# A layer of linear recurrence, retention and routed experts: token lists fetched per block, and down-weight splits on GpSimd

## The chip, the cores and the metric

The kernel runs on one core of a Trainium2 chip. The metric is the device time of one execution in microseconds (us). The engines of the core are TensorE (PE in the profile; PEld is its weight load), VectorE (DVE), ScalarE (ACT), GpSimd (POOL) and SyncE (SP, which here only issues DMAs).

## The reference

One layer over 2048 latent tokens and 256 context tokens of width 1024. A norm, an input projection, two groups of mixer heads (a bidirectional gated recurrence and a bidirectional retention) and an output projection come first. What the change touches is the second half, a mixture of experts with 64 routed experts of width 256, top 6, and one shared expert:

```python
def swiglu(x, w_gate, w_up, w_down):
    return (jax.nn.silu(x @ w_gate) * (x @ w_up)) @ w_down

    # routed_experts: token/expert pairs sorted by expert, padded to blocks of 128
    def run_block(args):
        tok, gw, e = args
        return swiglu(x[tok], w1[e], w3[e], w2[e]).astype(F32) * gw[:, None]
    ...
    return jax.ops.segment_sum(y.reshape(P, D), tok_buf, num_segments=N)

    # reference
    x = x + g2 * moe(modulate(rmsnorm(x, norm_ffn[l]), sh2, sc2), *ffn_args)
    return rmsnorm(x, norm_final)
```

So each routed block takes 128 tokens of one expert, multiplies by the gate and up weights (1024 x 512) and the down weights (256 x 1024), scales each row by its gate and adds it to the token's row of the output. All data are float32.

## The kernel before

The kernel has four parts in a row: `front` and `mixer_out` (to about 1210 us of the profile), `experts` (to 2776 us) and `final`. The change is in `experts`.

*Blocks.* `experts` runs 16 blocks of the shared expert (block numbers k = 0 to 15, tokens in order) and then the routed blocks (k = 16 = NT and up), 136 of them for this input. Their expert numbers and starts are worked out on the chip into `blocks_row`, and each engine runs its own `step(k, par, r)` in a hardware loop over pairs of blocks; `par` is the parity that picks one of two buffers. Engines meet only through semaphores.

*One block.* TensorE multiplies in three products of float32r parts: x_hi w_hi, x_hi w_lo, x_lo w_hi. For that each operand is split: ScalarE writes the high part, VectorE the low part (raw minus high). In step k TensorE does the gate/up products of block k into `ps_h`, between them the transposes of the gated hidden state of block k-1 (`ps_ht`), then the transposes of the gathered tokens of block k+1 (`ps_x`, L2283), and last the down products of block k-1 into `ps_y` (L2289). ScalarE and VectorE make `h_exp_t_hi` (L2108) and `h_exp_t_lo` (`copy_ht`, L2163), the tanh and gated product, and `x_exp_t_hi`/`x_exp_t_lo` (L2102, L2157). VectorE's `weigh` (L2185) multiplies `ps_y` by the row's gate and a modulation row into `y[par]`.

*Weights.* Each expert's weights are six pieces of 128x1024 (four gate/up, two down) in a ring of two slots. SyncE loads a piece when VectorE has made the low part of the piece that it replaces. When block k is the first of an expert (`change`, which loads two expert numbers into registers), ScalarE and VectorE split the four gate/up pieces of the next expert in step k (`split`, L2143: two pieces ahead of `copy_ht`, one after it, the last behind `copy_xt`), and its two down pieces in step k+1 (`split_d`, L2148, ahead of `weigh`).

*Tokens in and out.* Before the experts start, `enlist` scatters pairs (token, gate) of 8 bytes into `list_d` in DRAM, one list per expert. During the shared blocks GpSimd gathers the lists of all blocks with two indirect DMAs, TensorE transposes them, and VectorE copies them into the SBUF tables `who` and `gate`, one column for each block. In the routed loop GpSimd's queue has, for step k: `gather(k+2)` (L2031 copies a column of `who` into `take`, L2033 gathers 128 rows of 4 KB), then `scatter(k-1)` (L2039 copies a column into `give`; L2043 adds `y` to `sum_d` in DRAM by an indirect DMA with accumulation). The order of the adds is kept by the semaphore `added`: each add waits until the one before it has landed. `add(k)` (L2014) is the same for a shared block, with a direct DMA. The queue runs strictly in this order:

```python
            def step(k, par, r):
                gather(k + 2, par, r + 1)
                if isinstance(k, int) and k == NT:
                    add(NT - 1)
                else:
                    scatter(k - 1, 1 - par)
```

`sum_d`, `y` and `xg` appear in the profile as `sum_d` and `w_shared_raw` (`xg` and `y` lie in the buffer of the raw shared weights).

## Time and profile before

| what | value |
|---|---|
| median of 3 runs | 2836.76 us (2834.81 to 2844.94) |
| the profiled execution, its own time | 2836.76 us |
| its span | 2835.0 us, 51166 instructions |
| TensorE busy | 2541.6 us (90%) |
| VectorE busy | 1733.6 us (61%) |
| ScalarE busy | 1014.7 us (36%) |
| GpSimd busy | 991.8 us (35%) |
| DMA | 641.38 MB, mean 226 GB/s over the span |

The span runs from the first to the last instruction. An engine's busy time leaves out register, branch and DMA-issuing instructions of its sequencer; a sequencer is shown with a q behind its name (DVEq, POOLq). GpSimd's DMA issues do count as its instructions, with the time in which it makes their descriptors, not that of the transfer. "Idle before" is what the engine stood still ahead of an instruction, with the one that released it.

### The profile page before, as it was taken

What the parts mean: (1) busy time and instruction counts of PE and PEld (TensorE: products, weight loads), DVE (VectorE), ACT (ScalarE), POOL (GpSimd) and SP (SyncE); (2) the same over time, 40 slices, a digit from 0 to 9 for tenths busy, and PEclk for the clock granted to TensorE, in tenths of its full rate; (3) what the DMA queues carried; (4) which work ended last, traced back from release to release, by engine and by line L of the source; (5) the groups of instructions that cost most, each with busy time, mean ns of one, the idle gap of its engine ahead of it and who ended that gap; (6) DMA issues with size and microseconds to landing.
All of it is one profiled execution on the core that took longest, in us unless ns stands there. A gap on an engine that the chain in (4) does not pass through costs nothing. (4 is left out here: it accounts for less than half of the span.)

```text
span 2835.0 us, 51166 instructions
## 1 busy us (share of the span) xinstructions
PE 2541.6 (90%) x11957; PEld 2031.0 (72%) x11958; DVE 1733.6 (61%) x2714; ACT 1014.7 (36%) x1615; POOL 991.8 (35%) x1006
## 2 busy tenths in 40 slices
PE   7999999999849889669999999999998999999990
PEld 4787777777638777558777777777776788777780
DVE  4664564574236666664775775775589745686643
ACT  3212444323212222132442453543356422454422
POOL 1210035602245665521233433433333333343334
PEclk9999999999969998889999999999999999999995
DMA  7865768574456555255897887997789966698757
GB/s 276 312 256 200 266 229 307 198 277 163 163 211 227 167 167 167 86 162 124 280 291 207 238 258 222 292 276 212 193 262 356 301 186 155 165 341 267 211 107 270
DMA packets 239095, 641.38 MB, mean 226 GB/s; under 512 B 24108, under 2 KB 37744, under 8 KB 223536
## 3 DMA queue, kind: packets, MB, share of 16 engines
q1 hardware_dynamic: 188736, 459.72, 45.4%
q0 software_dynamic: 50288, 180.75, 26.0%
q8 instruction: 40, 0.66, 0.1%
q14 instruction: 31, 0.25, 0.0%
HBM read 463.06 MB, written 177.33 MB: 226 GB/s over the span
## 5 line engine op out<-in xcount | busy, mean ns | idle before, releaser
L2043 POOL DMA_INDIRECT sum_d<-w_shared_raw,give x136 | 235.7, 1733 | 786.6 <-DVE w_shared_raw L2185 560.2
L2143 DVE TENSOR_TENSOR w_exp_lo<-w_exp,w_exp_hi (+1 forms) x256 | 307.5, 1221 | 86.2 <-ACT w_exp_hi L2082 68.8
L2289 PE MATMUL ps_h<-w_exp_hi,x_exp_t_hi 128*128 (+1 forms) x1216 | 315.2, 402 | 31.6 <-ACT w_exp_hi L2082 25.8
L2082 ACT ACTIVATE w_exp_hi<-w_exp (+1 forms) x256 | 260.8, 1056 | 191.6 <-DMA w_exp<-in_experts 106.6
L2289 PE MATMUL ps_h<-w_exp_hi,x_exp_t_lo 128*128 (+1 forms) x1216 | 321.7, 406 | 0.0
L2289 PE MATMUL ps_h<-w_exp_lo,x_exp_t_hi 128*128 (+1 forms) x1216 | 311.1, 398 | 0.0
L2289 PEld LDWEIGHTS ps_h<-w_exp_hi,x_exp_t_hi 128*128 128x128 f32 x1216 | 229.2, 190 | 93.8 <-ACT w_exp_hi L2082 21.3
L1134 PE MATMUL ps_p<-wa_hi,hx_split 128*128 128x512 f32 x1088 | 278.0, 401 | 4.3 <-DVE kvqg_out L100 3.3
L2289 PEld LDWEIGHTS ps_h<-w_exp_lo,x_exp_t_hi 128*128 128x128 f32 x1216 | 230.3, 189 | 56.5
L2108 ACT ACTIVATE h_exp_t_hi<-ps_ht 128x256 fp32r<-128x256 f32 x152 | 58.1, 383 | 531.3 <-PE ps_ht L2298 510.7
L2289 PEld LDWEIGHTS ps_h<-w_exp_hi,x_exp_t_lo 128*128 128x128 f32 x1216 | 217.7, 189 | 41.4
L1134 PEld LDWEIGHTS ps_p<-wa_hi,hx_split 128*128 128x128 f32 x1088 | 204.9, 189 | 51.0 <-DVE kvqg_out L100 4.0
L2289 PE MATMUL ps_y<-w_exp_hi,h_exp_t_hi 128*128 (+1 forms) x608 | 205.9, 420 | 36.0 <-DVE h_exp_t_lo L2163 34.1
L2185 DVE SCALAR_TENSOR_TENSOR w_shared_raw<-ps_y,gate,g_row 128x512 f32<-128x512 f32 x272 | 191.1, 744 | 76.2 <-PE ps_y L2289 61.6
L2289 PE MATMUL ps_y<-w_exp_hi,h_exp_t_lo 128*128 (+1 forms) x608 | 192.6, 398 | 0.0
L2289 PE MATMUL ps_y<-w_exp_lo,h_exp_t_hi 128*128 (+1 forms) x608 | 192.3, 398 | 0.0
L2033 POOL DMA_INDIRECT w_shared_raw<-h_d,take x138 | 149.0, 1080 | 117.7 <-POOL take L2031 113.4
L2157 DVE TENSOR_TENSOR x_exp_t_lo<-ps_x,x_exp_t_hi 128x512 fp32r<-128x512 f32 x274 | 175.7, 683 | 16.5 <-ACT x_exp_t_hi L2102 16.2
L2163 DVE TENSOR_TENSOR h_exp_t_lo<-ps_ht,h_exp_t_hi 128x256 fp32r<-128x256 f32 x152 | 64.1, 422 | 177.4 <-ACT h_exp_t_hi L2108 168.9
L2283 PE MATMUL ps_x<-ident,w_shared_raw 128*128 128x128 f32 x1096 | 143.2, 273 | 31.1 <-DMA w_shared_raw<-h_d,take 31.0
L2283 PEld LDWEIGHTS ps_x<-ident,w_shared_raw 128*128 128x128 f32 x1096 | 125.7, 140 | 58.1 <-issue 42.7
L2102 ACT ACTIVATE x_exp_t_hi<-ps_x 128x512 fp32r<-128x512 f32 x274 | 148.5, 596 | 29.7 <-PE ps_x L2283 26.5
(276 smaller groups left out, 4396.4 us busy)
## 6 DMA issues: line engine op xcount, KB each, us to landing
w_exp<-in_experts SPq DMA_DIRECT2D x386, 512.0 KB
hx_split<-hx_d SPq DMA_DIRECT2D x54, 1024.0 KB, 6.0
rec_m<-rec_d SPq DMA_DIRECT2D x16, 1536.0 KB, 7.5
hx_d<-hx_split SPq DMA_DIRECT2D x18, 1024.0 KB, 7.0
wm_rest<-in_w_mod_rest POOLq DMA_DIRECT2D x16, 1024.0 KB, 6.1
rec_d<-kvqg_out SPq DMA_DIRECT2D x48, 256.0 KB, 4.2
xt<-in_xt POOLq DMA_DIRECT2D x18, 512.0 KB, 8.8
rec_d<-kt_kvf_out SPq DMA_DIRECT2D x32, 256.0 KB, 4.9
```

Source lines behind the costliest of these rows:

```text
L1134: last = pe.matmul(ps_p[:, s % 2], hx0[:, at, x, k].bitcast(F32R), wa[w][:, k, p % 2 * HD:(p % 2 + 1) * HD].bitcast(F32R), start=(m + k == ...
L2033: pool.indirect_dma_start(xg[:, par], None, h2_d[:, :], bass.IndirectOffsetOnAxis(take[:, par:par + 1], 0)).then_inc(gathered[par], 16)
L2043: pool.indirect_dma_start(sum_d[:, :], bass.IndirectOffsetOnAxis(give[:, par:par + 1], 0), y[:, par], None, compute_op=ALU.add).then_inc(a ...
L2082: act.activation(w[0][:, piece(e, i)].bitcast(F32R), raw(e, i), ACT.Copy).then_inc(gu_hi, 1)
L2102: act.activation(x_t[0][:, par, b * 512:(b + 1) * 512].bitcast(F32R), ps_x[:, b], ACT.Copy).then_inc(xt_hi, 1)
L2108: act.activation(h_t[0][:, par].bitcast(F32R), ps_t[:, 0:D_EXP], ACT.Copy).then_inc(ht_hi, 1)
L2143: dve.tensor_tensor(w[1][:, piece(e, i)].bitcast(F32R), raw(e, i), w[0][:, piece(e, i)], ALU.subtract).then_inc(gu_lo, 1)
L2157: dve.tensor_tensor(x_t[1][:, par, c].bitcast(F32R), src, x_t[0][:, par, c], ALU.subtract).then_inc(xt_lo, 1)
L2163: dve.tensor_tensor(h_t[1][:, par].bitcast(F32R), ps_t[:, 0:D_EXP], h_t[0][:, par], ALU.subtract).then_inc(ht_lo, 1)
L2185: dve.scalar_tensor_tensor(y[:, par, c], ps_y[:, i], gate[:, bass.ds(k, 1)], g2[:, c], ALU.mult, ALU.mult).then_inc(y_done, 1)
L2283: last = pe.transpose(ps_x[:, b, j * P:(j + 1) * P], xg[:, par, c:c + P], ident[:])
L2289: last = pe.matmul(out, x[:, j * P:(j + 1) * P].bitcast(F32R), w_part[:, bass.ds(w_at + j * stride, 512)].bitcast(F32R), start=(start and ...
```

## The change

It does three things. (1) The tables `who` and `gate` and all that fills them go. In their place GpSimd fetches, for each block, the 1 KB of its (token, gate) pairs from `list_d` straight into `take[:, par]` (one block ahead of its gather) and again into `give[:, par]` (ahead of its scatter), by direct DMAs whose address comes from a register load (`slots`). VectorE takes the gate from `give` and waits for its landing. (2) The low parts of the down weights are made by GpSimd (`split` in its program) and not by VectorE (`split_d`); for that GpSimd works out `change(k-1)` in each step, and VectorE no longer does. (3) VectorE splits the third gate/up piece ahead of `copy_ht` and not behind it. In the shared stage GpSimd makes its first gathers after block 3's add and not after block 10's.

```diff
+        take = sb("take", [P, 2, 2], U32)
+        give = sb("give", [P, 2, 2], U32)
...
+        def slots(eng, k):
+            first = eng.value_load(blocks_row[0:1, 1, bass.ds(k, 1)], min_val=0, max_val=LIST * NE // P + TAIL - 1)
+            return list_d[bass.ds(first * P, P)]
...
 GpSimd:
+            def split(e, i):
+                pool.wait_ge(wd_hi, e * N_D + i - N_GU + 1)
+                pool.tensor_tensor(w[1][:, piece(e, i)].bitcast(F32R), raw(e, i), w[0][:, piece(e, i)],
+                                   ALU.subtract).then_inc(wd_lo, 1)
+            for i in range(N_GU, N_GU + N_D):
+                split(0, i)
...
             enlist(pool, R, NT - 2, 0, list_d)
+            for i in range(N_GU, N_GU + N_D):
+                split(1, i)
             add(0)
...
-            pool.wait_ge(block_row_done, 2)
-            for c in range(2):
-                pool.indirect_dma_start(lists[:, c]..., list_d..., block_row[:, c:c + 1]).then_inc(lists_loaded, 16)
+            table(pool)
+            def load_take(k, par, r):
+                if r is not None:
+                    pool.wait_ge(gathered[par], r * 16)
+                pool.dma_start(take[:, par], slots(pool, k)).then_inc(take_loaded[par], 16)
 
             def gather(k, par, r):
+                pool.wait_ge(take_loaded[par], (r + 1) * 16)
                 wait_apart(pool, xt_done, (k - (NT + 1)) * 2)
-                pool.tensor_copy(take[:, par:par + 1], who[:, bass.ds(k, 1)]).then_inc(take_set, 1)
-                wait_apart(pool, take_set, k - (NT - 1))
                 pool.indirect_dma_start(xg[:, par], None, h2_d[:, :],
-                                        bass.IndirectOffsetOnAxis(take[:, par:par + 1], 0)).then_inc(gathered[par], 16)
+                                        bass.IndirectOffsetOnAxis(take[:, par, 0:1], 0)).then_inc(gathered[par], 16)
+            load_take(NT, 0, None)
+            load_take(NT + 1, 1, None)
             pool.wait_ge(gu_lo, N_GU)
             gather(NT, 0, 0)
             gather(NT + 1, 1, 0)
-            for k in range(11, NT - 1):
+            load_take(NT + 2, 0, 1)
+            for k in range(4, NT - 1):
                 add(k)
 
             def step(k, par, r):
+                before = change(pool, k - 1) if not isinstance(k, int) or k > NT else None
                 gather(k + 2, par, r + 1)
+                load_take(k + 3, 1 - par, r + 1 + par)
+                if before is not None:
+                    at_change(pool, before, split, range(N_GU, N_GU + N_D))
+                wait(pool, added, (k - 1) * 16)
+                pool.dma_start(give[:, par], slots(pool, k)).then_inc(give_loaded[par], 16)
                 if isinstance(k, int) and k == NT:
                     add(NT - 1)
                 else:
                     scatter(k - 1, 1 - par)
 
+            def scatter(k, par):
+                wait(pool, added, k * 16)
+                wait_apart(pool, y_done, (k + 1) * 2)
+                pool.indirect_dma_start(sum_d[:, :], bass.IndirectOffsetOnAxis(give[:, par, 0:1], 0),
+                                        y[:, par], None, compute_op=ALU.add).then_inc(added, 16)
...
 VectorE:
-            def split_d(e, i):
...
+                dve.wait_ge(give_loaded[par], (r + 1) * 16)
                 wait(dve, added, (k - 1) * 16)
                 dve.wait_ge(d_done, k + 1)
-                    dve.scalar_tensor_tensor(y[:, par, c], ps_y[:, i], gate[:, bass.ds(k, 1)], g2[:, c],
+                    dve.scalar_tensor_tensor(y[:, par, c], ps_y[:, i], give[:, par, 1:2].bitcast(F32), g2[:, c],
...
                 here = change(dve, k)
-                before = change(dve, k - 1) if not isinstance(k, int) or k > 0 else None
-                at_change(dve, here, split, range(2))
+                at_change(dve, here, split, range(3))
                 if not isinstance(k, int) or k > 0:
                     copy_ht(k - 1, 1 - par)
-                at_change(dve, here, split, range(2, 3))
...
                 if not isinstance(k, int) or k > 0:
-                    wait(dve, d_done, k - 1)
-                    at_change(dve, before, split_d, range(N_GU, N_GU + N_D))
                     weigh(k - 1, 1 - par, ...)
...
-                if k == 8: (wait for the lists, copy)
-                if k == 10: (copies into who and gate)
...
 TensorE:
-                if k == 9: (four transposes of the lists)
```

## Rows read from the trace of the kernel before

**Rows 1.** busy us (count) per engine by stage, clock, DMA share, GB/s
```profile
1210.00:1385.00 175.00, 157.07 (x683) 125.51 (x684) 97.30 (x199) 49.80 (x88) 34.54 (x41) 0.94 0.62 164
...
1385.00:2776.00 1391.00, 1317.16 (x6207) 1051.38 (x6205) 941.58 (x1321) 601.79 (x912) 490.50 (x540) 1.00 0.82 241
```

**Rows 2.** same view: every block changes expert, then a quiet stretch
```profile
2090.00:2210.00 120.00, 104.45 (x485) 81.31 (x484) 107.76 (x132) 76.77 (x104) 45.57 (x42) 1.00 1.02 341
...
2410.00:2450.00 40.00, 40.00 (x194) 32.65 (x193) 16.91 (x30) 9.09 (x18) 12.06 (x16) 1.00 0.51 116
```

**Rows 3.** GpSimd's instructions, 1385 to 2780: busy, mean ns, idle before, releasers
```profile
L2043 POOL DMA_INDIRECT sum_d<-w_shared_raw,give x136 | 235.7, 1733 | 786.6 <-DVE w_shared_raw L2185 560.2 <-DMA sum_d<-w_shared_raw,give 209.3 <-issue 17.1
```

**Rows 4.** GpSimd's timeline, quiet stretch: start, us, instruction, idle before
```profile
2431.32 1.60 POOL L2043 DMA_INDIRECT sum_d<-w_shared_raw,give  x1 [5.68 <-DVE w_shared_raw L2185]
...
2432.35 0.77 POOL L2031 COPY take<-who 128x1 uint32 x1
...
2433.95 1.01 POOL L2033 DMA_INDIRECT w_shared_raw<-h_d,take  x1 [0.83 <-POOL take L2031]
...
2440.84 1.61 POOL L2043 DMA_INDIRECT sum_d<-w_shared_raw,give  x1 [5.68 <-DVE w_shared_raw L2185]
```

**Rows 5.** waits of TensorE, 1385 to 2780: total us, times, longest
```profile
PE ps_y L2289 <- DVE h_exp_t_lo L2163: 32.2, 39, 2.1
...
PE ps_x L2283 <- DMA w_shared_raw<-h_d,take: 31.0, 20, 2.6
```

**Rows 6.** GpSimd's timeline, end of the stage
```profile
2769.38 1.60 POOL L2043 DMA_INDIRECT sum_d<-w_shared_raw,give  x1 [5.68 <-DVE w_shared_raw L2185]
...
2776.57 1.58 POOL L2043 DMA_INDIRECT sum_d<-w_shared_raw,give  x1 [5.39 <-DMA sum_d<-w_shared_raw,give]
```

**Rows 7.** GpSimd's timeline while weights are loading
```profile
1674.53 1.60 POOL L2043 DMA_INDIRECT sum_d<-w_shared_raw,give  x1 [7.58 <-DVE w_shared_raw L2185]
...
1677.16 1.01 POOL L2033 DMA_INDIRECT w_shared_raw<-h_d,take  x1 [0.83 <-POOL take L2031]
...
1685.23 1.68 POOL L2043 DMA_INDIRECT sum_d<-w_shared_raw,give  x1 [6.86 <-DMA sum_d<-w_shared_raw,give]
...
1694.93 1.96 POOL L2043 DMA_INDIRECT sum_d<-w_shared_raw,give  x1 [5.78 <-DMA sum_d<-w_shared_raw,give]
```

**Rows 8.** TensorE's timeline: transposes of gathered tokens, loaded, then quiet
```profile
1686.45 1.09 PE L2283 MATMUL ps_x<-ident,w_shared_raw 128*128 128x128 f32 x8 [1.85 <-DMA w_shared_raw<-h_d,take]
...
2434.59 1.03 PE L2283 MATMUL ps_x<-ident,w_shared_raw 128*128 128x128 f32 x8
```

**Rows 9.** single lines: ns min/median/max, first and last start, forms
```profile
L2148 DVE TENSOR_TENSOR w_exp_lo<-w_exp,w_exp_hi x130: 1210/1218/1250, 1222.3 to 2701.1; - x124, 128x1024 fp32r<-128x1024 f32 x6
...
L1524 POOL TENSOR_TENSOR h<-h,b_row x16: 2338/2398/2421, 854.9 to 1189.0; 128x1024 f32<-128x1024 f32 x16
...
L536 POOL DMA_DIRECT2D xt<-in_xt x18: 530/530/977, 1.3 to 125.5; - x18
...
L2014 POOL DMA_DIRECT2D sum_d<-w_shared_raw x16: 856/875/1002, 1250.1 to 1383.0; - x16
```

**Rows 10.** register loads, in the same columns
```profile
L1922 DVEq TENSOR_LOAD <-blocks_row x537: 297/309/554, 1381.3 to 2759.7; - x179
...
L1895 POOLq TENSOR_LOAD <-ends_row x1: 496/496/496, 1395.2 to 1395.2; - x1
```

**Rows 11.** timelines of GpSimd and VectorE: two moments, both reading SBUF
```profile
563.24 5.17 POOL L624 TENSOR_TENSOR tanh_i<-tanh_i,tanh_l 128x2307 f32<-128x2307 f32 x1 [4.66 <-ACT tanh_l L742]
...
562.85 0.88 DVE L98 TENSOR_TENSOR rot_tmp<-ps_p,rope 128x256 f32<-128x256 f32 x2
...
563.76 5.20 DVE L100 TENSOR_TENSOR kvqg_out<-kvqg_out,rot_tmp 128x512 f32<-128x512 f32 x1
...
2254.43 1.29 POOL L2039 COPY give<-who 128x1 uint32 x1
...
2254.47 1.22 DVE L2143 TENSOR_TENSOR w_exp_lo<-w_exp,w_exp_hi  x1
```

More of the change, by code:

```diff
@@ L1851, in experts @@
         g2 = sb("g2_row", [P, D])
-        who = sb("who", [P, 2 * P], U32)
-        gate = sb("gate", [P, 2 * P])
-        block_row = sb("block_rows", [P, 2], U32)
-        take = sb("take", [P, 2], U32)
-        give = sb("give", [P, 2], U32)
-        lists = R.eq6[:].rearrange("p b j e -> p (b j e)")[:, 0:4 * P].rearrange("p (c t w) -> p c t w", c=2, w=2)
+        take = sb("take", [P, 2, 2], U32)
+        give = sb("give", [P, 2, 2], U32)
         xg, y = pre[:, 0:2], pre[:, 2:4]
@@ L1878, in experts @@
         xs_loaded = [dma_sem(f"xs_loaded{i}") for i in range(STAGES)]
-        lists_loaded = dma_sem("lists_loaded")
+        take_loaded = [dma_sem("take_loaded0"), dma_sem("take_loaded1")]
+        give_loaded = [dma_sem("give_loaded0"), dma_sem("give_loaded1")]
         gathered = [dma_sem("gathered0"), dma_sem("gathered1")]
@@ L1886, in experts @@
         tab_own, bcol_done, brow_done, rows_done = sem("tab_own"), sem("bcol_done"), sem("brow_done"), sem("rows_done")
-        block_row_done, ids_done, lists_turned, who_done, take_set, give_set = (
-            sem(n) for n in "block_row_done ids_done lists_turned who_done take_set give_set".split())
         N_ROWS_DONE = 4
@@ L2072, in _ @@
             pool.wait_ge(gathered[1], (n + 1) * 16)
+            pool.wait_ge(take_loaded[0], (n + 2) * 16)
         @block.scalar
@@ L2144, in split @@
                                   ALU.subtract).then_inc(gu_lo, 1)
-            def split_d(e, i):
-                dve.wait_ge(wd_hi, e * N_D + i - N_GU + 1)
-                dve.tensor_tensor(w[1][:, piece(e, i)].bitcast(F32R), raw(e, i), w[0][:, piece(e, i)],
-                                  ALU.subtract).then_inc(wd_lo, 1)
             def copy_xt(k, par):
@@ L2235, in columns @@
                                                      ALU.mult, ALU.add))
-                    dve.tensor_scalar(block_row[:, c:c + 1], bcol[:, c, 1:2], float(LIST // P), float(NE * LIST // P + TAIL - 1),
-                                      ALU.max, ALU.min).then_inc(block_row_done, 1)
                     dve.tensor_scalar(bcol[:, c, 0:1], bcol[:, c, 0:1], float(NE - 1), None, ALU.min).then_inc(bcol_done, 1)
@@ L2252, in after @@
                     columns(tabs[0])
-                if k == 8:
-                    dve.wait_ge(lists_loaded, 32)
-                    dve.tensor_copy(lists[:, :, :, 0], lists[:, :, :, 0].bitcast(U32)).then_inc(ids_done, 1)
-                if k == 10:
-                    dve.wait_ge(lists_turned, 1)
-                    dve.tensor_copy(who[:], ps_r[:, 0:2 * P]).then_inc(who_done, 1)
-                    dve.tensor_copy(gate[:], ps_r[:, 2 * P:4 * P]).then_inc(who_done, 1)
-                    dve.wait_ge(who_done, 2)
                 if k == 5:
@@ L2268, in _ @@
                 split(0, i)
-            for i in range(N_GU, N_GU + N_D):
-                split_d(0, i)
             n = iterations(dve, step, after)
@@ L2346, in after @@
                     last.then_inc(brow_done, 1)
-                if k == 9:
-                    pe.wait_ge(ids_done, 1)
-                    pe.wait_ge(rows_done, N_ROWS_DONE)
-                    for w_ in range(2):
-                        for c in range(2):
-                            i = w_ * 2 + c
-                            last = pe.transpose(ps_r[:, i * P:(i + 1) * P], lists[:, c, :, w_], ident[:])
-                    last.then_inc(lists_turned, 1)
             n = iterations(pe, step, after)
```

15 lines of the change are left out of this document (removed).

## The prediction

> **What bounds the kernel.** The times by stage come first. The stretch from 1385 to 2776 us, the routed experts, is 1391 us, almost half of the span, at a granted clock of 1.00 [rows 1]; what the change does lies there and, for a few instructions, in the 175 us ahead of it. It holds 136 token blocks, one scatter-add each [rows 3], so a block takes 1391/136 = 10.23 us. A quiet block takes 9.52 us: two scatter starts in a quiet stretch are 2440.84 - 2431.32 us apart [rows 4], and TensorE is busy all 40 of 40 us there [rows 2]. So 136 x 9.52 = 1295 us is TensorE's own pace and 96 us are lost. The waits of TensorE name two causes: 32.2 us for the low part of the transposed hidden state (VectorE, 39 times), and 31.0 us for the gathered tokens (a DMA, 20 times) [rows 5]; the rest is the refill after such waits and the stretch in which experts change at every block. There, 2090 to 2210 us, DMA share is 1.02 at 341 GB/s and VectorE is busy 107.8 of 120 us [rows 2]; both are near their limit.
>
> The reader should then look at GpSimd, which looks idle (491 of 1391 us busy [rows 1]) and isn't free. Its queue is one serial loop: scatter-add, gather, wait until that scatter-add has landed, next scatter-add. In a quiet stretch this loop can turn in 7.2 us: the last scatter-add, released by the DMA, starts 2776.57 - 2769.38 us after the one before [rows 6]. Where weights are loading it took 10.70 and 9.70 us from scatter to scatter, each time released by the DMA [rows 7]. That happened 38 times, for 209.3 us [rows 3]. So in loaded stretches this loop is already as long as TensorE's block. It reaches TensorE through the gather, which stands behind the scatter in the queue. In a quiet block the gather starts at 2433.95, is used 10.2 us later (the transposes of the next block but one follow those at 2434.59 by 9.52 us, at 2444.11 [rows 4, 8]), and nobody waits. In the loaded stretch the gather that started at 1677.16 was used at 1686.45, 9.3 us later, with a wait [rows 7, 8]. So a loaded gather may be some 0.9 us later than the quiet position before TensorE stands still.
>
> **Part by part.** The sums below use the change pattern of this input: VectorE splits down weights 124 times inside the routed loop [rows 9], two for each change of expert, so 62 changes; in its timeline 37 of the 62 blocks with a change are followed directly by another one. That makes 25 runs of changes.
>
> *Taken from VectorE.* Two splits of 1.22 us [rows 9] and two register loads of 0.31 us [rows 10] with their branch, per change: about 3 us in the block that follows. Against this the third split now stands ahead of the low half of the hidden state, 1.22 us later. Net, the waits of 32.2 us [rows 5] should shrink to near none: between 0 and -32 us, and I expect most of it.
>
> *Table lookups out.* On GpSimd the copy of the take indices and its semaphore wait leave the way from scatter to gather, 1.6 of 2.63 us [rows 4]. The lookup of the lists in the shared stage goes too (two gathers, four transposes, three VectorE copies): a few tenths of a us on TensorE there; counted as 0, with -1 as the bound. The first adds now wait for the block table and the first two gathers, so the add of block 4 comes later by about 12 us (two loads, a gather and its landing). The y buffers are two deep, so an add has about one block of room; I cost it at 0, up to +4.
>
> *Added on GpSimd, each block.* Two direct DMAs of 1 KB with an address from a register. The trace has no such DMA; the nearest direct issues on this engine are 0.53 us (plain) and 0.88 us (accumulating) [rows 9]. I take 0.56, because these are plain. Each needs a register load, 0.50 us by the only one on this engine [rows 10], 0.31 us on VectorE as the lower bound, and some 0.3 us between DMAs. So 1.4 us each (1.1 to 1.7). The take list is loaded a block early and its landing is hidden. The give load is not: it stands behind the wait for the earlier scatter-add and ahead of the next one. The Trainium skill (DMA: Bandwidth & Descriptors, "Latency and other measured facts") puts the floor of a register load at about 600 ns; the rows say 0.31 and 0.50. By the page the 62 blocks with a change would gain 62 x 2 x 0.1 = 12 us on the sum.
>
> *Added on GpSimd, each change.* Two splits. A 128x1024 float32 two-input op took 2.40 us on this engine [rows 9], so 4.8 us, against 2.4 on VectorE.
>
> *The loop after the change.* Without splits: quiet 7.2 + 1.4 = 8.6 us, still under 9.52, hidden. Loaded: 10.2 (the mean of the two in rows 7) + 1.4 = 11.6 us. With splits, by instruction: scatter 1.6, change loads beyond it 0.5, gather and gap 1.3, take load 1.4, splits 5.1 with a gap, give load 1.4, which is 11.3 us; not shorter than the loaded loop, so 11.6 for both. Blocks: 62 x 11.6 = 719; the 25 blocks behind a run, whose weights still load, half way to quiet, 25 x 10.6 = 265; the other 49 x 9.55 = 468. Sum 1452 us. Each run may first use up the 0.9 us of room: -25 x 0.9 = -23. So 1429 us against 1391: +38 us. The gains on VectorE and the gather lie inside these 62 blocks and are worth nothing while GpSimd's loop is the longer one.
>
> *The shared read path.* At 563.24 GpSimd ran a two-input op of 5.17 us. VectorE's op with two SBUF inputs, begun 0.5 us later, took 5.20 us instead of 0.69 and ended with it; the ops just before, with one input in PSUM, were not held [rows 11]. The other way round, a GpSimd copy of 0.20 us took 1.29 beside a weight split on VectorE [rows 11]. The new GpSimd splits meet VectorE's remaining weight splits where changes follow each other, 37 times. A held split costs TensorE something only where the loop above leaves no room for it: I take +5 us; bounds 0 and 37 x 1.2 = 44. The rule that speaks here is in the Trainium skill (SBUF — State Buffer, "Who interferes with whom"): a VectorE instruction with two SBUF inputs and a GpSimd one that reads SBUF exclude each other for a whole instruction. By that rule, the trace agrees (5.20 for 0.69 us), a held VectorE split waits up to 2.4 us, twice the 1.2 above.
>
> Sum: +38 + 5 = +43 us. The profiled execution is 2835.0 us of span and 2836.76 us in all, which is the median of the three runs too. Forecast 2880 us.
>
> **Rivals.**
> 1. *VectorE's relief wins; faster.* If a GpSimd step with splits fits in about 10 us (loads of 0.31 us, the issue of the take load under the gather, landings faster because weights are asked for later), the loop does not bind and both waits go: -32 - 31 = -63 at most, 2774 us; with half of it about 2800. For it: GpSimd is busy only 35% and 560 us of its idle time is waiting for VectorE's y [rows 3]. Against: 11.3 us by instruction. It decides at a loop of 10.2 us. Chance 0.20.
> 2. *They cancel, within 0.5%.* Loop near 10.6 us in blocks with a change, relief of 20 to 30 us: 2837 +- 14. Chance 0.12.
> 3. *Worse.* Issues of 0.88 us and loads of 0.6 make the loaded loop 12.6: 62 x 12.6 + 25 x 11.1 + 468 - 23 = 1504, +113; with part of the 44 us of held splits about 2950, and 2994 with all. For it: the copies of GpSimd beside VectorE's splits show that even small SBUF reads get held. Chance 0.20.
> 4. The forecast, +15 to +80 us: 0.48.
>
> **Numbers.** About 14 us (0.5%) is what a measurement of this kernel can tell from no change. Slower by more: forecast and rival 3, 0.68. Same: 0.12. Faster: 0.20. The range 2815 to 2940 leaves out the lower part of rival 1 and the upper part of rival 3. The likeliest case alone is 2852 to 2917.
>
> **What would show it.** After the change: distances of scatter starts near 11.5 us in blocks with a change and 9.5 in quiet ones; GpSimd's wait for VectorE's y (560 us) down to under 150; TensorE's wait for the gather up from 31 to 60 us or more; its wait for the low hidden state well under 32; some VectorE splits at 2 to 3.5 us instead of 1.22; direct DMA issues of 0.5 to 0.9 us. The prediction is wrong if the GpSimd step with splits is near 10 us, if the give load's landing is what VectorE waits for, or if the added loads leave 2090 to 2210, bound by DMA now, as it is and the rest gains.

## The result and the profile after

| | before | after |
|---|---|---|
| median of 4 runs each | 2840.85 us | 2887.28 us (2881.91 to 2892.74) |
| ratio | | 1.0163, 95% interval [1.0128, 1.0198] |
| profiled execution, its own time | 2836.76 us | 2856.53 us |
| first to last scatter-add of the routed blocks | 1381.1 us | 1422.2 us |

The kernel is slower by 1.6%, some 46 us; 2880 was forecast. The profiled execution of after is one beside the 4 of the median. It shows only 20 us of the loss, because its stages ahead of the experts, which the change does not touch, happened to run 22 us shorter. So stages are compared and not ends: the shared stage to the first scatter-add grew by 1.6 us, the routed stage by 41.1 us (1395.45 to 2776.57 before, 1374.92 to 2797.13 after). So nearly all of the loss is in the routed stage.

Engines by stretch in after: the routed stage, then the two stretches of [rows 2] (columns as in [rows 1]).

```profile
1373.00:2797.00 1424.00, 1321.40 (x6170) 1052.59 (x6170) 895.04 (x1187) 594.92 (x905) 849.66 (x662) 0.99 0.80 233
2090.00:2210.00 120.00, 103.61 (x465) 81.41 (x464) 104.93 (x112) 75.31 (x100) 90.16 (x59) 0.96 1.00 330
2410.00:2450.00 40.00, 40.00 (x194) 32.66 (x193) 17.09 (x31) 7.42 (x16) 17.51 (x17) 1.00 0.58 136
```

GpSimd is busy 850 us and not 491 [rows 1]. VectorE gave away 124 splits (151 us at 1.22) and dropped only from 942 to 895 us. The number behind the last count, the granted clock, is 0.96 where experts change at every block; it was 1.00 [rows 2]. The quiet stretch is as it was.

GpSimd's groups in after, 1385 to 2800 (columns as in [rows 3]):

```profile
L2010 POOL TENSOR_TENSOR w_exp_lo<-w_exp,w_exp_hi x122 | 302.4, 2503 | 3.3 <-ACT w_exp_hi L2097 0.3
L2070 POOL DMA_INDIRECT sum_d<-w_shared_raw,give x135 | 244.3, 1810 | 90.5 <-DVE w_shared_raw L2192 42.9 <-issue 42.2 <-DMA sum_d<-w_shared_raw,give 5.4
L2042 POOL DMA_INDIRECT w_shared_raw<-h_d,take x133 | 143.4, 1078 | 60.2 <-issue 44.4 <-PE ps_x L2274 15.8
L2037 POOL DMA_DIRECT2D take<-list_d x133 | 78.3, 589 | 26.6 <-issue 26.0
L2060 POOL DMA_DIRECT2D give<-list_d x134 | 75.6, 564 | 391.6 <-issue 391.6
```

The wait for VectorE's y fell from 560.2 us [rows 3] to 42.9: the queue hardly waits for its data any more. Its idle time, 391.6 us, lies ahead of the give load (L2060), and the profile puts it down to "issue"; in the program the wait there is the one for the landing of the scatter-add before. So the queue now turns at its own pace, as fast as landings or its own instructions allow.

TensorE's waits in after, 1385 to 2800 (columns as in [rows 5]):

```profile
PE ps_y L2280 <- DVE h_exp_t_lo L2169: 39.3, 33, 2.6
PE ps_x L2274 <- DMA w_shared_raw<-h_d,take: 33.8, 21, 3.5
PE ps_h L2280 <- DVE w_exp_lo L2154: 16.3, 13, 3.4
PE ps_h L2280 <- issue: 3.4, 11, 0.5
PE ps_y L2280 <- issue: 2.6, 9, 0.3
```

Neither of the two waits of before went away [rows 5], and a third is new: for the low part of the gate/up weights, which VectorE makes. The reason is in VectorE's own row. Here is that row in before, then in after, and behind it GpSimd's (columns as in [rows 9]):

```profile
L2143 DVE TENSOR_TENSOR w_exp_lo<-w_exp,w_exp_hi x256: 1208/1221/1281, 1230.0 to 2690.4; - x124, 128x1024 fp32r<-128x1024 f32 x4
...
L2154 DVE TENSOR_TENSOR w_exp_lo<-w_exp,w_exp_hi x256: 1206/1224/5773, 1204.7 to 2709.5; - x124, 128x1024 fp32r<-128x1024 f32 x4
...
L2010 POOL TENSOR_TENSOR w_exp_lo<-w_exp,w_exp_hi x130: 2346/2411/3433, 1199.2 to 2722.5; - x124, 128x1024 fp32r<-128x1024 f32 x6
```

A split that never took more than 1.28 us now takes up to 5.77. Here is one such moment, in after's timeline, the rows of the three engines that matter:

```profile
2104.55 2.39 POOL L2010 TENSOR_TENSOR w_exp_lo<-w_exp,w_exp_hi  x1
2104.63 5.67 DVE L2154 TENSOR_TENSOR w_exp_lo<-w_exp,w_exp_hi  x3 [1.01 <-ACT w_exp_hi L2093]
2107.80 1.76 POOL L2070 DMA_INDIRECT sum_d<-w_shared_raw,give  x1 [0.31 <-issue]
...
2110.22 0.41 DVE L2169 TENSOR_TENSOR h_exp_t_lo<-ps_ht,h_exp_t_hi 128x256 fp32r<-128x256 f32 x1
...
2111.04 0.73 PE L2280 MATMUL ps_y<-w_exp_hi,h_exp_t_hi 128*128 x2 [2.51 <-DVE h_exp_t_lo L2169]
...
2111.61 0.63 PE L2280 MATMUL ps_y<-w_exp_lo,h_exp_t_hi 128*128 x2
2111.79 4.76 POOL L2010 TENSOR_TENSOR w_exp_lo<-w_exp,w_exp_hi  x2
...
2112.53 5.11 DVE L2154 TENSOR_TENSOR w_exp_lo<-w_exp,w_exp_hi  x1
2112.74 1.05 PE L2280 MATMUL ps_y<-w_exp_hi,h_exp_t_hi 128*128 x2
...
2118.99 0.56 POOL L2060 DMA_DIRECT2D give<-list_d  x1 [2.45 <-issue]
2119.88 1.75 POOL L2070 DMA_INDIRECT sum_d<-w_shared_raw,give  x1 [0.33 <-issue]
```

Three VectorE splits take 5.67 us and not 3.66, as a GpSimd split runs beside the first of them. Behind them stands the low half of the hidden state, and TensorE waits 2.51 us for it. At 2112.53 one VectorE split takes 5.11 us. The second of two GpSimd splits ends at 2116.55, and the VectorE split 1.09 us later, about its own length: it was held behind both and got no turn between them. And two matmuls that took 0.63 us take 1.05, because TensorE, which had stood still for 2.51 us just before, now runs at half its clock. The three stretches below show the clock (columns as in [rows 1]; 0.57 in the second):

```profile
2105.00:2112.00 7.00, 4.49 (x25) 3.60 (x24) 6.97 (x8) 5.75 (x9) 6.37 (x6) 1.00 0.65 223
2112.00:2116.00 4.00, 4.00 (x13) 3.11 (x12) 4.00 (x3) 1.06 (x1) 4.00 (x2) 0.57 1.03 283
2116.00:2120.00 4.00, 3.74 (x18) 2.74 (x17) 4.00 (x4) 1.06 (x1) 1.23 (x3) 1.00 1.02 364
```

*Two tables by kernel.* Each kernel but after and before is one of the experiments below. The first takes TensorE's time from the first to the last of the 136 routed blocks apart: its waits, and half of the time at half clock (the spells of the record of the granted clock, added up), since that half is lost. What is left is called its own pace. It is a sum of what the records show, not a measurement of what each part would give back.

| kernel | stage | waits | half of the time at half clock | rest |
|---|---|---|---|---|
| before | 1385.9 | 67.3 | 3.4 | 1315.2 |
| after | 1426.7 | 95.9 | 18.8 | 1312.0 |
| list loads alone | 1404.4 | 80.5 | 8.6 | 1315.3 |
| splits alone | 1420.7 | 84.1 | 35.9 | 1300.7 |
| after, second list load | 1488.7 | 123.6 | 52.9 | 1312.2 |
| after, fills for splits | 1385.9 | 77.3 | 20.5 | 1288.1 |
| before, buffers moved | 1377.7 | 73.4 | 15.4 | 1288.9 |
| after, buffers moved | 1425.2 | 110.8 | 23.9 | 1290.5 |
| weigh first, buffers moved | 1361.4 | 78.9 | 3.4 | 1279.1 |

From before to after: waits +28.6 us, half clock +15.4 us, pace -3.2 us, together +40.8. The rest is not the same in all kernels whose quiet blocks take the same time: with the splits alone it is 14.5 us less than in before, and no run says why. So single entries of this table are good to some 10 us only.

The second is the mean distance in us between scatter starts on GpSimd, by the place of the block: the first of a run of changes (24 distances; in after GpSimd makes no split in that step), a change behind a change (37, with splits), the block behind a run (25, with splits), and quiet ones (49).

| kernel | first | change behind change | behind a run | quiet |
|---|---|---|---|---|
| before | 10.25 | 11.77 | 10.24 | 9.06 |
| after | 11.41 | 11.63 | 11.08 | 9.00 |
| list loads alone | 10.88 | 11.42 | 10.85 | 9.08 |
| splits alone | 9.73 | 12.90 | 10.27 | 9.16 |
| after, second list load | 12.01 | 12.03 | 11.68 | 9.35 |
| after, buffers moved | 11.14 | 11.79 | 11.09 | 8.95 |
| after, fills for splits | 11.22 | 10.70 | 10.88 | 9.06 |

From before to after: 24 x 1.16 - 37 x 0.14 + 25 x 0.84 - 49 x 0.06 = 41 us. The loss sits in the first blocks of the runs and in the blocks behind them. Where a change follows a change, the distance was 11.77 us already and did not grow.

What ends GpSimd's waits tells why. In before, in those 37 blocks, it waited 197 us in all ahead of its scatters for VectorE's y and only 29 us for a landing; in the 25 blocks behind a run 101 us for landings and 55 for y. In after its idle time ahead of the give load is 6.1 us in a first block, where it makes no split, 0.9 in a change behind a change, where its two splits take 5.1 us, and 1.5 behind a run. So its splits went into time in which it had waited for y. The give load, which stands between the landing and the next scatter, had no such room.

### The profile page after: what moved, and what is told of

Read it like the earlier page. It is cut to its first block and busy times, and to the rows that moved or that the text cites. A ratio compares the mean times of both kernels' runs of the same rounds, so it can differ in the third digit from the quotient of the medians.

```text
span 2854.9 us, 52119 instructions
## 1 busy us (share of the span) xinstructions
PE 2541.4 (89%) x11953; PEld 2029.2 (71%) x11954; DVE 1692.9 (59%) x2579; ACT 1014.7 (36%) x1615; POOL 1364.5 (48%) x1136
## 5 line engine op out<-in xcount | busy, mean ns | idle before, releaser
L2154 DVE TENSOR_TENSOR w_exp_lo<-w_exp,w_exp_hi (+1 forms) x256 | 401.8, 1604 | 74.5 <-ACT w_exp_hi L2093 65.5
L2010 POOL TENSOR_TENSOR w_exp_lo<-w_exp,w_exp_hi (+1 forms) x130 | 321.9, 2500 | 13.2 <-ACT w_exp_hi L2097 10.1
L2280 PEld LDWEIGHTS ps_h<-w_exp_hi,x_exp_t_hi 128*128 128x128 f32 x1216 | 228.1, 189 | 88.9 <-ACT w_exp_hi L2093 20.5
L2070 POOL DMA_INDIRECT sum_d<-w_shared_raw,give x136 | 246.1, 1810 | 91.1 <-DVE w_shared_raw L2192 42.9
L2060 POOL DMA_DIRECT2D give<-list_d x136 | 76.7, 564 | 399.2 <-issue 391.6
L2192 DVE SCALAR_TENSOR_TENSOR w_shared_raw<-ps_y,give,g_row 128x512 f32<-128x512 f32 x272 | 191.3, 744 | 100.0 <-PE ps_y L2280 87.2
L2274 PE MATMUL ps_x<-ident,w_shared_raw 128*128 128x128 f32 x1096 | 144.2, 275 | 34.0 <-DMA w_shared_raw<-h_d,take 33.8
```

The source lines that it names most:

```text
L2010: pool.tensor_tensor(w[1][:, piece(e, i)].bitcast(F32R), raw(e, i), w[0][:, piece(e, i)], ALU.subtract).then_inc(wd_lo, 1)
L2060: pool.dma_start(give[:, par], slots(pool, k)).then_inc(give_loaded[par], 16)
L2070: pool.indirect_dma_start(sum_d[:, :], bass.IndirectOffsetOnAxis(give[:, par, 0:1], 0), y[:, par], None, compute_op=ALU.add).then_inc(adde ...
L2154: dve.tensor_tensor(w[1][:, piece(e, i)].bitcast(F32R), raw(e, i), w[0][:, piece(e, i)], ALU.subtract).then_inc(gu_lo, 1)
L2192: dve.scalar_tensor_tensor(y[:, par, c], ps_y[:, i], give[:, par, 1:2].bitcast(F32), g2[:, c], ALU.mult, ALU.mult).then_inc(y_done, 1)
L2274: last = pe.transpose(ps_x[:, b, j * P:(j + 1) * P], xg[:, par, c:c + P], ident[:])
```

## The experiments

Each was timed beside the kernel before on the same chip. Ratios are to that, with the 95% interval.

**The change once more.** The same kernel, for the size of the effect on the chip of the first experiments.

> The changed kernel as it is, beside the others of this call. Both theories expect the ratio of the first measurement again, 1.013 to 1.020 (36 to 56 us over the kernel before). Its profile should show a loss of about 40 us behind the start of the expert stage and none ahead of it, since the code ahead of it is the same; the 22 us by which the first profile started that stage earlier should not come back.

2887.41 us, 1.0173 [1.0154, 1.0191]. TensorE's waits, 1385 to 2800: gather 34.5, low hidden state 33.1, low gate/up weights 15.3 us. The routed stage takes 1422.6 us (1422.2 in the first profile) and begins at 1400.4 us, not at 1374.9. The effect and its three waits repeat, and the 22 us ahead of it do not come back. All lists of waits below run to 2800 too; where the stage goes on behind 2800, up to 2.1 us of the wait for the low hidden state lie outside them.

**List loads alone.** GpSimd loads take and give lists per block; VectorE keeps the down splits and the old order of its splits.

```diff
 GpSimd, against after:
-                if before is not None:
-                    at_change(pool, before, split, range(N_GU, N_GU + N_D))
...
 VectorE, against after:
-                at_change(dve, here, split, range(3))
+                at_change(dve, here, split, range(2))
...
+                at_change(dve, here, split, range(2, 3))
...
+                    wait(dve, d_done, k - 1)
+                    at_change(dve, before, split_d, range(N_GU, N_GU + N_D))
```

> The kernel before with the other part: GpSimd fetches the list of each block into take and give by direct DMAs, VectorE keeps all splits, in the old order. Loop theory: 1.4 us are added between the landing of one scatter-add and the start of the next, so in the some 50 blocks with weight loads the loop is near 11.6 us instead of 10.2: 15 to 40 us slower. Port theory: nothing of GpSimd's new work reads SBUF as a tensor, VectorE is not held: within 8 us of the kernel before.

2856.41 us, 1.0058 [1.0039, 1.0077], so some 17 us.

```profile
PE ps_x L2272 <- DMA w_shared_raw<-h_d,take: 47.2, 36, 2.5
PE ps_y L2278 <- DVE h_exp_t_lo L2161: 26.1, 28, 2.0
```

TensorE's wait for the gathered tokens grows from 31.0 [rows 5] to 47.2 us. The wait for the low hidden state shrinks by 6.1, all waits together grow by 13.2, and the half clock costs 5.2 more. This is the longer queue of GpSimd by itself: the first blocks and those behind a run have a distance longer by 0.6. The loop theory holds, at its low end; its 11.6 us for the loaded blocks meets 11.42 where a change follows a change, but that is shorter than before (11.77), not 1.4 longer.

**Splits alone.** The tables stay; only the down splits go to GpSimd.

```diff
 GpSimd:
+                before = change(pool, k - 1) if not isinstance(k, int) or k > NT else None
                 gather(k + 2, par, r + 1)
+                if before is not None:
+                    at_change(pool, before, split, range(N_GU, N_GU + N_D))
...
 VectorE:
-                    at_change(dve, before, split_d, range(N_GU, N_GU + N_D))
```

> The kernel before with one part of the change: the low parts of the down weights are made by GpSimd; the tables who and gate stay, and VectorE keeps two gate/up pieces ahead of the hidden state and one behind. Loop theory (GpSimd's serial loop of scatter, gather, loads and splits is the bound, as predicted): without the two list loads the loop with splits is about 1.6 + 2.6 + 5.1 + 0.7, some 10 us, so it doesn't bind and VectorE's relief counts: 15 to 30 us faster than before. Port theory (what costs is VectorE's weight splits held while GpSimd reads SBUF for its own): GpSimd's splits are here as in the changed kernel, so most of the loss stays: 10 to 40 us slower than before, and VectorE's splits take 1.5 us and more in the mean instead of 1.22.

2881.5 us, 1.0154 [1.0135, 1.0172], some 43 us. TensorE's waits, VectorE's splits and GpSimd's scatter-adds in it:

```profile
PE ps_h L2292 <- DVE w_exp_lo L2156: 46.6, 21, 3.1
PE ps_x L2286 <- DMA w_shared_raw<-h_d,take: 33.8, 17, 3.5
PE ps_y L2292 <- DVE h_exp_t_lo L2171: 1.5, 1, 1.5
```

```profile
L2156 DVE TENSOR_TENSOR w_exp_lo<-w_exp,w_exp_hi (+1 forms) x249 | 428.2, 1739 | 52.3 <-ACT w_exp_hi L2095 46.1 <-issue 1.9
```

```profile
L2053 POOL DMA_INDIRECT sum_d<-w_shared_raw,give x133 | 228.5, 1718 | 472.9 <-DVE w_shared_raw L2193 379.9 <-DMA sum_d<-w_shared_raw,give 66.1 <-issue 27.0
```

Here the relief of VectorE can be seen: the wait for the low hidden state is nearly gone, 3.6 us over the whole stage for 32.2 [rows 5]. But 46.6 us of another wait stand in its place: for the gate/up low parts, whose splits take 1739 ns in the mean. GpSimd still waits 379.9 us for VectorE's y, and in the blocks where a change follows a change (12.90 us, the longest of all kernels) 73 of its 80 us of waiting ahead of the scatter are for VectorE. So with the splits alone GpSimd's queue is not what binds there; by these waits the held VectorE splits are. Another cause could be that the slower splits free the weight buffers later, so that weights land later. The traces speak against it: ScalarE waited 99.5 us for weights in before, 35.2 here and 79.2 in after. The port theory holds, a little above its range. Both parts together cost 48 us; alone they cost 17 and 43.

**The order of VectorE's splits.** After, with the third split behind the low half of the hidden state.

```diff
-                at_change(dve, here, split, range(3))
+                at_change(dve, here, split, range(2))
                 if not isinstance(k, int) or k > 0:
                     copy_ht(k - 1, 1 - par)
+                at_change(dve, here, split, range(2, 3))
```

> The kernel after, with VectorE's third gate/up split behind the low half of the hidden state again and not ahead of it. Theory 'held splits are the price, and the order only says which of two waits shows it': TensorE's wait for the low hidden state falls from 39 to under 10 us, its wait for the low part of the gate/up weights rises from 16 to some 45 us, time 2880 to 2895 us, ratio 1.014 to 1.019. Rival 'the third split ahead of the hidden state is itself the loss': 2855 to 2865 us, ratio 1.007, the first wait near 0 and the second still near 16.

2888.84 us, 1.016 [1.0141, 1.018]. The waits: low hidden state 10.9, low gate/up weights 34.1, gather 50.6 us. The order decides which wait shows the loss, not its size. That the gather's wait grows too, from 33.8, no expectation had.

**One more list load.** After, with a second 1 KB load right behind the give load.

```diff
                 pool.dma_start(give[:, par], src).then_inc(give_loaded[par], 16)
+                wait_apart(pool, spare_loaded[par], r * 16)
+                pool.dma_start(spare[:, par], src).then_inc(spare_loaded[par], 16)
```

> The kernel after with one more list load of 1 KB in each step of GpSimd, into a spare buffer that nobody reads, right behind the give load: some 0.9 to 1.2 us of GpSimd's queue per block, no VectorE work and no SBUF read. Theory of the prediction 'GpSimd's loop is the longer one in the 62 blocks with a change and the 25 behind them': 87 x 1 = 87 us, at least 60, ratio above 1.037. Rival 'the loop has room in most blocks and the held VectorE splits set the time': 0 to 20 us, ratio 1.016 to 1.023.

2947.64 us, 1.0386 [1.0356, 1.0416]: 60 us over after for one DMA issue of 544 ns per block, with its wait.

```profile
PE ps_x L2281 <- DMA w_shared_raw<-h_d,take: 67.5, 38, 4.6
PE ps_y L2287 <- DVE h_exp_t_lo L2176: 38.3, 25, 3.3
PE ps_h L2287 <- DVE w_exp_lo L2161: 13.5, 9, 3.8
```

The rival (0 to 20 us) falls. The distances grow by 0.60, 0.40, 0.60 and 0.35 us in the four places: the loop has no room anywhere but in the longest quiet stretches. So in after more time in GpSimd's loop makes every kind of block longer: the loop binds.

**Fills for splits.** After, with each GpSimd split replaced by two memsets of a spare tile, which read nothing from SBUF; the low parts of the down weights are zeros, so that part of the down product is left out.

```diff
-                pool.tensor_tensor(w[1][:, piece(e, i)].bitcast(F32R), raw(e, i), w[0][:, piece(e, i)],
-                                   ALU.subtract).then_inc(wd_lo, 1)
+                wait_apart(pool, wd_lo, m)
+                pool.nop(nofuse=True)
+                pool.memset(spare[:], 0.0).then_inc(filled, 1)
+                wait_apart(pool, filled, m + 1)
+                pool.memset(spare[:], 0.0).then_inc(wd_lo, 1)
```

> The changed kernel with each of GpSimd's splits replaced by two fills of a spare tile that take about as long (2.4 us with their waits) and read nothing from SBUF; the low parts of the down weights are left out (zeros). Loop theory: GpSimd's queue is as long as in the changed kernel, so it stays 30 to 45 us slower than before. Port theory: VectorE is no longer held, its splits are 1.22 us again and the kernel is within 10 us of the kernel before or faster, by up to 30 us.

2838.15 us, 0.9991 [0.9975, 1.0008]. VectorE's splits are back at their old time:

```profile
L2163 DVE TENSOR_TENSOR w_exp_lo<-w_exp,w_exp_hi x248 | 294.9, 1223 | 103.1 <-ACT w_exp_hi L2102 88.8 <-issue 10.4
```

The port theory seems to hold, and at first sight the reads are worth all 49 us. But two more things differ in this kernel. The fills are shorter (748 and 726 ns, so 1.5 us for a split of 2.5), which shortens the loop too; and TensorE's quiet block takes 9.32 us and not 9.50, which no split of GpSimd can explain, as none runs there. The next four runs are for that.

**Results written aside.** After, with GpSimd's splits as they were but their result in a spare tile, the same zeros as low parts; each split also waits for the end of the one before.

```diff
+                wait_apart(pool, wd_lo, m)
-                pool.tensor_tensor(w[1][:, piece(e, i)].bitcast(F32R), raw(e, i), w[0][:, piece(e, i)],
+                pool.tensor_tensor(spare[:].bitcast(F32R), raw(e, i), w[0][:, piece(e, i)],
                                    ALU.subtract).then_inc(wd_lo, 1)
```

> The kernel after, with GpSimd's down splits kept in time, place and operands read (5 us per change of expert), but their result written to a spare tile; the low parts of the down weights are zeros for TensorE. It leaves out the x_hi w_lo product's contribution in the down projection (the matmuls still run, on zeros). Control for the run with fills. Theory 'the port carries the whole 49 us between fills and splits': the reads are still there, so 2887 us, ratio 1.016. Theory 'zeros in the low parts make TensorE's block 0.2 us shorter (9.33 instead of 9.52), which gives 135 x 0.2 = 27 us in that run': 2887 - 27 = 2860 us, ratio 1.007, and a quiet block of TensorE at 9.33 us; the share of the port is then the distance from here to the run with fills, 22 us. Theory 'GpSimd's busy time, not its reads': the same as the port theory in time, VectorE's splits at 1.22 us instead of 1.6.

2875.0 us, 1.0127 [1.01, 1.0154]; the quiet block takes 9.50 us. The zeros do not make TensorE faster. The time lies between the two theories. VectorE's splits:

```profile
L2161 DVE TENSOR_TENSOR w_exp_lo<-w_exp,w_exp_hi x256: 1207/1224/3737, 1230.2 to 2732.8; - x124, 128x1024 fp32r<-128x1024 f32 x4
```

The longest takes 3.74 us and not 5.77: with 0.23 us between two GpSimd splits VectorE gets its turn after the first. Above 1.22 us each, and without what successive ones overlap, VectorE's splits were held for 58 us in all, 91 and 96 in the two profiles of after. That goes with 12 us less than after, though GpSimd's queue is a little longer. It need not be the cause, as the next run shows.

**The same edit on the kernel with list loads alone** (VectorE's down splits write aside, low parts zeros).

```diff
-                dve.tensor_tensor(w[1][:, piece(e, i)].bitcast(F32R), raw(e, i), w[0][:, piece(e, i)],
+                wait_apart(dve, wd_lo, e * N_D + i - N_GU)
+                dve.tensor_tensor(spare[:].bitcast(F32R), raw(e, i), w[0][:, piece(e, i)],
                                   ALU.subtract).then_inc(wd_lo, 1)
```

> The kernel with the list loads alone (VectorE keeps the down splits), with VectorE's down splits written to a spare tile and zeros as low parts of the down weights for TensorE (that part of the down product is left out of the result). Against the list loads alone (2856 us, ratio 1.006). Theory 'zeros make TensorE's block 0.2 us shorter': 2830 us, ratio 0.996, quiet block 9.33 us. Theory 'the 0.2 us came from something else in the run with fills (GpSimd not reading SBUF)': 2856 us, ratio 1.006, quiet block 9.52 us.

2875.85 us, 1.0121 [1.0103, 1.0138], 20 us slower than without the edit, which neither theory had. The quiet block stays at 9.50 us, so zeros are out again. Waits grew by 11 us and the half-clock loss by 15; why, stays open. It warns that 12 us between such edited kernels prove little.

**Buffers moved, in before.** Only the order of allocation changes, so `x_exp_t` begins at byte 197952 of a partition and not at 200096.

```diff
         g2 = sb("g2_row", [P, D])
+        x_t = [sb("x_exp_t_hi", [P, 2, KC * P]), sb("x_exp_t_lo", [P, 2, KC * P])]
+        th = sb("tanh_e", [P, 2, D_EXP])
+        hg = sb("h_gated", [P, 2, D_EXP])
+        h_t = [sb("h_exp_t_hi", [P, 2, D_EXP]), sb("h_exp_t_lo", [P, 2, D_EXP])]
         who = sb("who", [P, 2 * P], U32)
...
```

> The kernel before with one change of layout: the buffers of the transposed tokens and hidden states (x_exp_t, tanh_e, h_gated, h_exp_t) are allocated ahead of the tables and not behind them, so x_exp_t begins at byte 197952 of a partition and not at 200096. Instructions are the same. In the run with fills x_exp_t happened to begin at the same place within 128 bytes (64) as here; in the others at 32 or 0. Theory 'the place of x_exp_t in SBUF sets TensorE's pace': the quiet block goes from 9.52 to 9.33 us, 135 x 0.19 = 26 us, ratio 0.991. Rival 'the shorter block of the run with fills came from something else': 9.52 us, ratio 1.000.

2824.22 us, 0.9963 [0.9951, 0.9976]. The quiet block, from the timeline:

```profile
2416.03 1.98 PE L2289 MATMUL ps_h<-w_exp_hi,x_exp_t_hi 128*128 x8
...
2425.35 1.98 PE L2289 MATMUL ps_h<-w_exp_hi,x_exp_t_hi 128*128 x8
```

Eight matmuls take 1.98 us (2.04 in before), a block 9.32 us. So the place of these buffers was the second difference in the run with fills. It gives 26 us of TensorE's pace, of which the routed stage keeps 8: 6 us went into longer waits and 12 into the half clock. The whole kernel gains 11 us, where 26 were expected.

**Buffers moved, in after.**

```diff
         g2 = sb("g2_row", [P, D])
+        x_t = [sb("x_exp_t_hi", [P, 2, KC * P]), sb("x_exp_t_lo", [P, 2, KC * P])]
...
         take = sb("take", [P, 2, 2], U32)
```

> The kernel after with the same change of layout (x_exp_t begins at 64 within 128 bytes and not at 0). Theory 'place': quiet block 9.32 us, 2887 - 26 = 2861 us, ratio 1.007; against the run with fills (0.999) the rest, some 20 us, is then what the two SBUF reads of GpSimd's splits cost. Rival 'fills against splits is the whole 49 us': 2887 us, ratio 1.016.

2883.13 us, 1.018 [1.0155, 1.0205]. The pace is better by 21.5 us, waits and half clock are worse by 20; no gain is left. The quiet block is the one forecast, but the time is that of the rival. A faster TensorE is worth nothing here: one more sign that another engine's loop binds. And it is the fair partner of the run with fills, at the same pace of TensorE: 45 us between the medians, 54 by the two ratios (the two ran on different chips), 38 between the routed stages of the profiles. They come from the distances where a change follows a change (11.79 to 10.70, 37 x 1.09 = 40 us).

**Weigh first.** Before, with VectorE's `weigh` ahead of its two down splits: y is ready earlier, nothing changes engine.

```diff
-                    wait(dve, d_done, k - 1)
-                    at_change(dve, before, split_d, range(N_GU, N_GU + N_D))
                     weigh(k - 1, 1 - par, ...)
+                    at_change(dve, before, split_d, range(N_GU, N_GU + N_D))
```

> The kernel before, with VectorE's weigh of block k-1 ahead of the two down splits and not behind them; nothing is moved to another engine. Theory 'the serial loop of GpSimd (scatter, gather, landing) sets TensorE's wait for the gather, and VectorE's y comes late to it in blocks with a change': y comes 2.4 us earlier in 62 blocks, the gather wait falls from 31 to under 15 us, 2820 to 2835 us, ratio 0.993 to 0.998. Rival 'y is early enough, and the down splits now come 1.2 us too late for the down products': ratio 1.000 to 1.006 with a wait for the low down weights in TensorE.

2837.27 us, 0.9987 [0.9976, 0.9998].

```profile
PE ps_y L2288 <- DVE h_exp_t_lo L2163: 69.2, 62, 3.1
PE ps_h L2288 <- ACT w_exp_hi L2082: 3.1, 6, 0.6
PE ps_x L2282 <- DMA w_shared_raw<-h_d,take: 0.5, 1, 0.5
```

The gather wait is gone (0.5 us for 31.0), and 37 us more of waiting for the low hidden state have taken nearly all of it, which neither theory had. Each of the two waits hides the other.

**Weigh first and buffers moved.** The best version found.

```diff
         g2 = sb("g2_row", [P, D])
+        x_t = [sb("x_exp_t_hi", [P, 2, KC * P]), sb("x_exp_t_lo", [P, 2, KC * P])]
...
-                    at_change(dve, before, split_d, range(N_GU, N_GU + N_D))
                     weigh(k - 1, 1 - par, ...)
+                    at_change(dve, before, split_d, range(N_GU, N_GU + N_D))
```

> The kernel before with weigh ahead of the two down splits and with the change of layout. Theory 'both add up': 0.9987 x 0.991 = 0.990, 2813 us, TensorE's wait for the gather near 0. Rival 'a faster TensorE only waits longer for VectorE and GpSimd': ratio 0.994 to 0.999.

2816.57 us, 0.9936 [0.9919, 0.9953], faster than both kernels. Each edit gives a little, and here they add, from what each gave when measured: 0.9987 x 0.9963 = 0.9950. The remaining wait is one of VectorE's (low hidden state, 74.4 us, 61 times).

## Why the prediction was right, and where it was not

*The total and its sign* held: 2880 forecast, 2887 measured, inside the 2852 to 2917 of the likeliest case. Of the steps below several missed, and the misses cancel; that part is luck.

*The step "The loop after the change": its pieces and its length held, its rise over before did not.* Forecast: 11.6 in blocks with a change, 10.6 in the 25 behind a run, 9.55 in the others. Measured: 11.41 (first), 11.63 (change behind change), 11.08, 9.00. These four, times their counts, give 1422 us against the 1429 forecast. The direct DMA issues took 0.564 and 0.589 us (0.56 forecast), a split on GpSimd 2.50 in the mean (2.40), the register load 0.29 in the median (0.50 taken, 0.31 the lower bound). GpSimd's wait for y fell to 42.9 us (under 150 forecast). One more load of 544 ns costs 60 us, which shows by an experiment that the loop binds in after. The Trainium skill (DMA: Bandwidth & Descriptors, "Latency and other measured facts") puts the floor of a register load at about 600 ns; the 275 loads here have a median of 292 ns, and the measurement decides.

But a loss is a rise over before, and for before the step took 10.2 us, the mean of two distances [rows 7], in all 62 blocks with a change. It added the 1.4 us of the give load to that. In 37 of the 62 the distance was 11.77 already, because GpSimd waited for VectorE's y and not for its own loop, and there it did not grow. The 41 us came from the 24 first blocks (+1.16 us each) and the 25 behind a run (+0.84 each). The stretch of ten changes in a row near 2100 to 2200 us went only from 11.68 to 11.86 us, close to one of the signs by which the prediction called itself wrong; the other half of that sign, that the rest gains, did not come. Quiet blocks came at 9.00 and not at 9.55; they took 9.06 in before too. Both are below TensorE's own 9.50, as scatter-adds that are late after a run catch up. The 11.08 of the blocks behind a run makes up for it in the sum. The shared stage, taken at 0 up to +4 us, grew by 1.6.

*The step "Taken from VectorE" missed.* The wait for the low hidden state was to shrink to near none and is 39.3 us (33.1 in the second profile). With the splits alone it did fall to 3.6 us. With the third split ahead of `copy_ht` it is back, and with that order undone it is 10.9 us: VectorE's splits ahead of `copy_ht` are often held. The prediction knew of the 1.22 us of the move and did not multiply them by the holding: 5.67 us for three splits in the timeline above.

*The term of the shared read path, +5 us, was mis-sized*, and it is the term that was chosen near the bottom of its bounds. With the splits alone it is the whole loss, 43 us, about the upper bound of 44, in a kernel whose GpSimd queue still waits 379.9 us for y. The bound counted 37 meetings of 1.2 us; the profiles show 44 held splits and 91 us held in after, 125 us with the splits alone, because one VectorE instruction can wait for two GpSimd ones (5.11 us). By the Trainium skill (SBUF — State Buffer, "Who interferes with whom") a VectorE instruction with two SBUF inputs and a GpSimd one that reads SBUF exclude each other for a whole instruction; the trace agrees, and shows that back to back this is two.

*So the split of the sum, +38 and +5, is not shown.* The loop alone, list loads without splits, costs 17 us; the splits alone cost 43; both cost 48. So they overlap; a likely reason is that a block whose scatter is late anyway doesn't pay for a late split again. How much of the 48 the reads would cost in after isn't settled. The run with fills removes reads and also 2 us of queue for each change; a fill as long as a split wasn't run. The run with results aside suggests some 10 us, and its counterpart shows that such edits bring 20 us of their own.

*The place of the wait missed too.* TensorE's gather wait was to go from 31 to 60 or more; it is 33.8. The late loop showed in three waits together (67.3 to 95.9 in all), and, by the first table, one third of the loss in no wait at all: TensorE at half clock behind its waits, 15 us, which no step had. Had the loss been judged by the waits alone, 29 of 41 us would have been found.

*The rivals.* Relief wins: its mechanism exists (32.2 to 3.6 us with the splits alone) and was paid back in every kernel with GpSimd's splits. It was to decide at a loop of 10.2 us; the loop is 11.4 to 11.6. Cancel: the ratio of 1.0163 is clear of 0.5%. Worse: the loaded loop at 12.6 didn't come, as issues and register loads were at the low end; the 44 us of held splits did come, as the 43 us of the splits alone, but not on top.

## What to carry to other kernels

An engine with 65% idle time may be the head of a serial loop: take the shortest distance at which the loop ever turned, add what you mean to put into it, and compare that with the block of the bounding engine. Do this for each kind of block by itself, with the distance that it has now and with what ended the loop's wait there: where the loop waited for another engine, the addition costs nothing at first. Moving SBUF-to-SBUF work from VectorE to GpSimd while VectorE goes on with the same kind of work can cost more than it frees: here 151 us of work moved, 125 us were held, and the kernel lost 43. Count the holding at the full length of all GpSimd instructions in a row, on each VectorE instruction that others wait for. When a replacement run changes buffer sizes, look at a stretch that the edit can't touch before its time is put down to the edit.

## What was not expected of the hardware

- *A held instruction waits for more than one.* VectorE's split of 1.22 us took 5.11 us beside two GpSimd splits in a row (4.76 us), at most 5.77 in after and 6.32 in its second profile; with 0.23 us between the two GpSimd splits at most 3.74.
- *Half clock behind short waits.* In before TensorE ran 6.8 us of the routed stage at 1.2 GHz, in after 37.5, with the splits alone 71.7, with a second list load 105.8. In the case shown it had just stood still for 2.51 us, and nine of the ten spells at half clock in after follow a standstill of 1.7 to 3.4 us.
- *The place of the stationary operand.* In a matmul `x_exp_t` is the stationary operand, loaded ahead (PEld), and the expert weights are the moving one. With `x_exp_t` at byte 197952 or 201024 of a partition (64 within 128 bytes) a quiet block took 9.32 us; at 200096 (32) 9.52, at 198016 or 202112 (0) 9.50. The three other buffers moved with it; which one matters, and whether it is its place within 128 bytes or against the expert weights (which begin at 46400, 64 within 128), no run tells apart.
